# Windowed attention in an eight-core Trainium2 kernel: keys as the stationary operand, whole query strips as the moving one

## The chip, the cores and the metric

One program runs on the 8 cores of a Trainium2 chip, each core on its own half of one of four sequences. The metric is the device time of the slowest core in microseconds (us), the median of several executions. Engines are called as in the profile: PE is TensorE (PEld its weight load), DVE VectorE, ACT ScalarE, POOL GpSimd, SP the engine that issues most DMAs. L12 is line 12 of the kernel.

## The reference

One encoder layer. Both halves of the mix come from one projection of the normed input: an S5 state-space part and a neighbourhood attention on a 64-column grid.

```python
hn = rms_norm(h, norm_pre[i])
u_s, z_s, q, k, v, z_n = jnp.split(hn @ w_in[i], splits, axis=-1)
y_s = s5_bidirectional(u_s, ...)                      # 32 groups of 16 channels
y_s = gelu(y_s); y_s = y_s * sigmoid(y_s @ w_glu + b_glu) * silu(z_s)
y_n = neighborhood_attention_2d(q, k, v, na_rpb[i]) * jax.nn.silu(z_n)
h = h + rms_norm(concat(y_s, y_n) @ w_out[i], norm_post[i])
h = h + sigmoid(h @ w_ple_gate[i]) * rms_norm(p[i] @ w_ple[i], ple_norm[i])
# attention: 8 heads of 64; the query at (row r, column c) sees 8 rows x 16 columns of keys,
# rows clip(r-4, 0, 120) .. +8, columns clip(c-8, 0, 48) .. +16, with a learned relative bias
probs = softmax(scores * 64**-0.5 + bias)
```

## The kernel before

Four phases follow each other, with a barrier of all engines between them. `phase_a` normalises the input and projects u and z_s, and builds the state-space factors. `phase_states` (states stage) computes chunk states for 32 groups and, between them and after them, the "fills": projections of 512 columns into PSUM for k, v, q and z_n, 134 of them, of which 106 (`late`) come after the groups. A fill of q or k is evicted by DVE (`evict_T`, L899, times a row of norms), one of v or z_n by ACT (`evict`, L867 and L873; z_n with Silu). Beside the late fills DVE runs the 128 steps of a recurrence, four small operations each (`step`, L925 to L932), three steps for two fills, so that they end with late fill 86; from step 64 on ACT copies each state to `hist` with two activations. Fills rotate over four PSUM banks.

`phase_attend` (attend stage) runs 32 rounds. A round R takes 128 queries (two grid rows) through 8 heads, and one group g = R of the state-space outputs. For each head, `scores` (L1169) makes five matmuls, each 128 keys by the 128 queries over the 64 channels of the head; ACT takes exp of four tiles (L1111) and of the fifth (L1115); DVE multiplies the 640 columns with a table of exp(bias) (L1229), zero outside the window; `values` (L1181), three heads later, makes five matmuls with the probabilities as the stationary operand and V (64 columns and a column of ones, which gives the softmax's sum) as the moving one, 65 columns each. `heads_out` on DVE divides by the sum and multiplies with silu(z_n), per four heads (L1243, L1245, L1250); PE transposes the result (L1150), ACT copies it (L1131). Between the heads PE does the state-space part: `rotate` twice (L1197, 8 matmuls of 64 columns into bank 5, copied by ACT at head 2 and DVE at head 4, L1123) and `outputs` after head 6 (L1207 to L1216, 17 matmuls of 5,120 columns into bank 6, copied by ACT, L1099). POOL builds two matrices a round for `rotate` (`build_powers`, L601), each when the one four before it was used.

The table of exp(bias) has 5 x 128 columns a head and is the same for rounds 0 to 29. Rounds 30 and 31 have tables of their own, loaded into the same tile by POOL when the last product with the old one is done, and passed through exp on ACT (L1088).

`phase_tail` reads y and the attention output from DRAM and does the rest; it is not touched.

All work is in an order that is written out by hand; engines meet at semaphores, and the order of an engine's queue is that of its program. SP's queue in the attend stage holds the loads of keys, queries and z_n for four rounds at once, the loads of TZ (the Toeplitz factors of one group, 8 DMAs) and the stores.

## Time and profile before

| | |
|---|---|
| three runs | 1602.62, 1604.86, 1604.88 us, median 1604.86 |
| profiled execution | 1604.56 us, slowest core (core 5) spans 1603.0 us; the eight cores 1581.6 to 1603.0 us |
| PE, DVE, ACT, POOL busy | 1229.6, 897.4, 724.4, 464.7 us |
| late fills of the states stage | about 535 to 721 us of the span |
| attend stage | about 724 to 1246 us |
| tail | about 1246 to 1603 us |

Busy time of PE counts modelled ends of pipelined matmuls: a row of five matmuls that starts 0.65 us before the next row occupies PE for 0.65 us, whatever its own duration says. So lengths of work on PE are read here from start to start. The granted clock is TensorE's; 1.00 means 2.4 GHz, 0.50 means 1.2 GHz, and a value between is a mean over the stretch.

### The profile page before, as it was taken

The page shows a single profiled execution, that of the slowest core. Times are in us where ns is not written, and L with a number is a line of the kernel's source. Part 1 is how long each engine was busy: PE and PEld are TensorE (multiplying, and loading weights), DVE is VectorE, ACT ScalarE, POOL GpSimd, SP SyncE. Part 2 cuts the span into 40 slices and gives each one's busy share as a digit, 9 for nine tenths or more (in the row PEclk, how much of TensorE's full clock was granted, in tenths as well). Part 3 has the DMA queues.
Part 4 walks back from the last instruction along what each step waited for, and adds up shares of the span by engine and source line. Part 5 has one row for each costly group of instructions (what it writes and reads, how often), then busy time and mean ns, then how long its engine had stood idle before and what let it go on. Part 6 is the DMA issues. An engine that isn't in the chain of part 4 may idle for free. (4 is left out here: it accounts for less than half of the span.)

```text
span 1603.0 us, 27432 instructions; the slowest of 8 cores (1581.6 to 1603.0 us)
## 1 busy us (share of the span) xinstructions
PE 1229.6 (77%) x8240; PEld 640.8 (40%) x8240; DVE 897.4 (56%) x1694; ACT 724.4 (45%) x1368; POOL 464.7 (29%) x576
## 2 busy tenths in 40 slices
PE   0768999803677999890898888989954269999997
PEld 0233444301344444340555555655632024444443
DVE  4888872203534687730555555555522147888886
ACT  1435232102344227841555454555543536676664
POOL 5233222064878112102222222222211312222321
PEclk9989888755799999995667676666676579999999
DMA  9568565299863456439233523323334994444431
GB/s 159 82 106 133 105 148 88 80 130 109 115 85 74 100 116 117 106 109 170 62 89 88 119 79 86 96 78 91 78 47 56 230 219 135 148 145 151 151 126 79
DMA packets 169744, 179.81 MB, mean 112 GB/s; under 512 B 45033, under 2 KB 150633, under 8 KB 168834
## 3 DMA queue, kind: packets, MB, share of 16 engines
q1 hardware_dynamic: 112578, 134.73, 31.8%
q0 software_dynamic: 57024, 43.34, 21.1%
q8 instruction: 71, 1.16, 0.3%
q14 instruction: 71, 0.58, 0.1%
HBM read 163.04 MB, written 57.24 MB: 137 GB/s over the span
## 5 line engine op out<-in xcount | busy, mean ns | idle before, releaser
L1229 DVE TENSOR_TENSOR sb_PT<-sb_PT,sb_tab 128x640 bf16<-128x640 bf16 (+1 forms) x256 | 157.4, 624 | 264.5 <-ACT sb_PT L1115 219.5
L1111 ACT ACTIVATE sb_PT<-ps 128x512 bf16<-128x512 f32 x256 | 154.5, 604 | 212.8 <-PE ps L1169 212.5
L1169 PE MATMUL ps<-sb_QT,sb_KT 64*128 64x128 bf16 x1264 | 166.7, 262 | 104.5 <-ACT sb_PT L1115 40.3
L601 POOL TENSOR_TENSOR sb_MMr<-sb_II,sb_sc 128x896 bf16<-128x896 bf16 x64 | 113.8, 1784 | 320.6 <-PE ps L1197 320.6
L349 PE MATMUL ps<-sb_xt,sb_wu 128*128 128x512 bf16 x768 | 191.7, 415 | 12.0 <-DVE sb_ut L526 11.9
L1169 PEld LDWEIGHTS ps<-sb_QT,sb_KT 64*128 64x128 bf16 x1264 | 94.4, 111 | 164.0 <-issue 150.1
L349 PEld LDWEIGHTS ps<-sb_xt,sb_wu 128*128 128x128 bf16 x768 | 80.3, 105 | 121.8 <-issue 84.2
L778 PE MATMUL ps<-sb_xn,sb_wq 128*128 128x512 bf16 (+1 forms) x544 | 123.4, 382 | 4.8 <-ACT sb_sv L867 2.4
L601 POOL TENSOR_TENSOR sb_MM<-sb_II,sb_sc 128x896 bf16<-128x896 bf16 x64 | 108.8, 1740 | 49.8 <-PE ps L814 49.8
L1498 PE MATMUL ps<-sb_wout,sb_msT 128*128 128x512 bf16 x512 | 118.5, 385 | 4.9 <-DMA sb_wout<-w_out 3.0
L1498 PE MATMUL ps<-sb_wgate,sb_h1T 128*128 128x512 bf16 x512 | 118.5, 386 | 4.2 <-DMA sb_wgate<-w_gate 2.9
L782 PE MATMUL ps<-sb_wq,sb_xn 128*128 128x512 bf16 x528 | 119.0, 379 | 2.6 <-DVE sb_sg L899 2.6
L255 POOL DMA_DIRECT2D sb_xt<-xT x128 | 68.0, 594 | 143.5 <-PE ps L349 143.5
L1181 PE MATMUL ps<-sb_V,sb_PT 128*128 128x65 bf16 x1264 | 99.9, 221 | 2.7 <-DVE sb_PT L1229 1.0
L1337 POOL TENSOR_SCALAR sb_s<-sb_s 128x1 f32<-128x1 f32 x64 | 26.3, 411 | 240.4 <-ACT sb_sqt L1410 238.0
L908 DVE CAST sb_zb<-ps 128x512 bf16<-128x512 f32 x64 | 41.5, 683 | 96.9 <-DMA sb_npre<-npre 61.4
L1410 ACT ACTIVATE sb_sqt<-ps 128x1024 bf16<-128x1024 f32 x64 | 65.5, 1023 | 55.5 <-PE ps L1498 52.4
L814 PE MATMUL ps<-sb_zb,sb_MM 128*128 128x64 bf16 x672 | 38.6, 202 | 62.9 <-DVE sb_zb L908 56.6
L1209 PE MATMUL ps<-sb_U,sb_TZ 128*128 128x448 bf16 (+6 forms) x224 | 84.7, 402 | 0.0
L899 DVE TENSOR_TENSOR sb_sg<-ps,sb_rsb 128x512 bf16<-128x512 f32 (+1 forms) x68 | 46.0, 676 | 63.2 <-PE ps L778 63.1
L1181 PEld LDWEIGHTS ps<-sb_V,sb_PT 128*128 128x128 bf16 x1264 | 64.7, 112 | 36.7 <-issue 22.6
L778 PEld LDWEIGHTS ps<-sb_xn,sb_wq 128*128 128x128 bf16 x544 | 52.6, 100 | 66.8 <-issue 13.3
(168 smaller groups left out, 2200.3 us busy)
## 6 DMA issues: line engine op xcount, KB each, us to landing
sb_xt<-xT POOLq DMA_DIRECT2D x128, 128.0 KB, 6.8
sb_xr<-x_own SPq DMA_DIRECT2D x32, 512.0 KB, 4.8
out<-sb_et SPq DMA_DIRECT2D x32, 512.0 KB, 2.6
sb_TZ<-kk_d SPq DMA_DIRECT2D x256, 60.0 KB, 2.6
u_d<-sb_ut SPq DMA_DIRECT2D x16, 512.0 KB, 6.1
sb_U<-u_d SPq DMA_DIRECT2D x64, 128.0 KB, 11.7
sb_xn<-xTn POOLq DMA_DIRECT2D x64, 128.0 KB, 7.0
v_d<-sb_sv SPq DMA_DIRECT2D x34, 130.0 KB, 1.9
```

The lines of the kernel that those rows point to most:

```text
L255: d_xt[n % 3].start(q.dma_start(out=xt[n % 3][:, kt, :], in_=xsrc[:, kt, n * 512:(n + 1) * 512]))
L349: ins = q.matmul(B.f32(k), lhsT=wu[:, kt, c0 + ct * 128:c0 + (ct + 1) * 128], rhs=x[:, kt, :], start=(kt == 0), stop=(kt == 7))
L601: return q.tensor_tensor(out=MM[:].rearrange("p k (w c) -> p k w c", w=2), in0=II[:].rearrange("p (w c) -> p w c", w=2).unsqueeze(1).broad ...
L778: ins = q.matmul(B.f32(f)[:, 0:w], lhsT=wq[:, kt, w0 + i * 128:w0 + (i + 1) * 128], rhs=x[:, kt, 0:w], start=(kt == 0), stop=(kt == 7))
L782: ins = q.matmul(B.f32(f), lhsT=x[:, kt, t0:t0 + 128], rhs=wq[:, kt, w0:w0 + 512], start=(kt == 0), stop=(kt == 7))
L1111: B.emptied(k, q.activation(out=PT[h % 4][:, 0:4, :], in_=B.f32(k).rearrange("p (a b) -> p a b", a=4), func=AF.Exp))
L1169: ins = q.matmul(B.f32(k)[:, (n % 4) * 128:(n % 4 + 1) * 128], lhsT=KT[lo, hp, third * 512 + pt * 128:third * 512 + (pt + 1) * 128], rhs=Q ...
L1181: ins = q.matmul(B.f32(k)[:, (h % 4) * 65:(h % 4) * 65 + 65], lhsT=PT[h % 4][:, n, :], rhs=V[:, third * 4 + pt, h, :], start=(n == 0), sto ...
L1209: q.matmul(y[:, :, dl * 8:64], lhsT=tz[:, (7 + dl) * 128:(8 + dl) * 128], rhs=u[:, :, 0:64 - dl * 8], start=False, stop=False)
L1229: q.tensor_tensor(out=PT[h % 4][:, 0:n, :], in0=PT[h % 4][:, 0:n, :], in1=tab[:, h * 5:h * 5 + n, :], op=ALU.mult).then_inc(s_prob, 1)
L1410: q.activation(out=sq[:], in_=B.two((nm, R)), func=AF.Square, accum_out=x[:, 2 * k:2 * k + 1]).then_inc(s_sq, 1)
L1498: ins = q.matmul(B.two(k)[:, cs], lhsT=lhsT[:, kt, :], rhs=w[:, kt, cs], start=(kt == 0), stop=(kt == n - 1))
```

## The change

**Attention.** The work is cut by keys. Keys are stored in four strips of 16 columns, so that 128 keys are 8 grid rows of one strip. All queries that see them lie in 16 rows (8 at the two ends) and 24 or 32 columns. One fill (`Fill`, `score_fills`) is one matmul of scores with these 128 keys stationary and 512 or 384 queries moving, one exp, one product with a table (two where key block 7 is cut), and two matmuls of values: V of the keys beside 64 columns of ones is the stationary operand, and the probabilities move. The output of a head pair p, head e and block of 8 query rows gathers in one PSUM bank over all strips of two key blocks, the numerator in 64 partitions and the sum, repeated, in the other 64; a matmul with zeros opens the bank. There are 4 x 9 x 2 key blocks, 256 fills, 8 fills to a group g of the state-space part. ACT takes Ln of the sums (`logs`), then Exp of minus that; DVE multiplies with silu(z_n) and twice with PSUM (`heads_out`), and no transpose is left, since the output is already channels by tokens.

**Banks.** Scores use banks 0 and 1, the sums banks 3 to 7; both `rotate` products of a group and its `outputs` share bank 2. Both copies of `rotate` are DVE's. The `outputs` are cut in three parts, behind fills 5, 6 and 7.

**Tables.** One table of exp(bias) rows is made in the states stage (`gt`, exp on ACT at g = 8), stored to DRAM and read back shifted for each pair by 40 DMAs; rounds with tables of their own are gone. Keys, queries and V of a head pair are loaded at once, with 34 DMAs.

**States stage.** z_n is made transposed like q, evicted by DVE with L899's form, and ACT applies Silu in SBUF one fill later.

```diff
@@ phase_states
+                if g == 8:
+                    d_gt.wait(e, 0)
+                    q.activation(out=gt[:], in_=gt[:], func=AF.Exp).then_inc(s_gt, 1)
...
-                if nm not in ("q", "k"):
+                if nm == "v":
                     return
                 B.wait_full(e, f)
...
+        def silu(e, q, f):
+
+            if f[0] == "zn":
+                B.wait_read(e, f)
+                s = sg[ng[f] % 8]
+                q.activation(out=s[:], in_=s[:], func=AF.Silu).then_inc(s_silu, 1)
@@ phase_attend: banks
+        for f in range(NF + LAG):
+            if f < NF:
+                B.take(("s", f), f % 2)
+                g, r = f // 8, f % 8
+                if r == 1:
+                    B.take(("rot", g, 0), 2)
+                if r == 3:
+                    B.take(("rot", g, 1), 2)
+                if r == 5:
+                    B.take(("y", g), 2)
+            v = f - LAG
+            if v >= 0 and fills[v].b <= 7 and first_of[(fills[v].p, fills[v].b, fills[v].e)] == v:
+                B.take(("acc", fills[v].p, fills[v].e, fills[v].b), 3 + n_acc % 5)
+                n_acc += 1
@@ SP
+        def load_pair(e, q, p):
...
+            d.start(q.dma_start(out=KT[p % 2][:], in_=dr["k_d"][p]))
+            d.start(q.dma_start(out=QT[p % 2], in_=dr["q_d"][p]))
+            vs = vdv.rearrange("(r a k) e -> k r a e", a=4, k=16)
+            for kr in range(8):
+                nb = 9 if kr < 4 else 8
+                for a in range(4):
+                    d.start(q.dma_start(out=V[p % 2][kr * 16:kr * 16 + 16, a:4 * (nb - 1) + a + 1:4, :],
+                                        in_=vs[:, kr:8 * (nb - 1) + kr + 1:8, a, 192 * p:192 * p + 192]))
@@ ACT
+            for f in range(NF + LAG + 2):
+                if f < NF:
...
+                    B.emptied(k, q.activation(out=PT[f % 8][0:F.K, 0:F.n], in_=B.f32(k)[0:F.K, 0:F.n], func=AF.Exp))
+                if f - LAG - 1 in closing:
+                    logs(e, q, *closing[f - LAG - 1])
+                if f >= 8 and f % 8 == 0:
+                    k = ("y", f // 8 - 1)
+                    B.wait_full(e, k)
+                    B.emptied(k, q.activation(out=U[:, f // 8 - 1, :], in_=B.f32(k), func=AF.Copy))
@@ PE
+            for f in range(NF + LAG):
+                if f < NF:
+                    scores(e, q, f)
+                if f >= LAG:
+                    values(e, q, f - LAG)
+                if f < NF:
+                    g, r = f // 8, f % 8
+                    if r in (1, 3):
+                        rotate(e, q, g, r // 2)
+                    if r >= 5:
+                        outputs(e, q, g, r - 5)
@@ DVE
+            for f in range(NF + LAG + 3):
+                if f < NF:
+                    biased(e, q, f)
+                if f < NF and f % 8 in (2, 4):
+                    rotated(e, q, f // 8, f % 8 // 2 - 1)
+                if f - LAG - 2 in closing and closing[f - LAG - 2][1] == 1:
+                    heads_out(e, q, closing[f - LAG - 2][0], closing[f - LAG - 2][2])
```

How the change moves instructions. First PE's queue in the attend stage, before, from the product of head 3 to the start of the outputs of a round (L1169 scores, L1181 values, L1197 rotate, L1150 transposes, L1207 outputs):

```order
L1169 MATMUL ps<-sb_QT,sb_KT 128x128 x5
L1181 MATMUL ps<-sb_V,sb_PT 128x65 x5
L1197 MATMUL ps<-sb_ST,sb_MMr 128x8x8 x7
L1197 MATMUL ps<-sb_ST,sb_identM 128x8x8
L1169 MATMUL ps<-sb_QT,sb_KT 128x128 x5
L1181 MATMUL ps<-sb_V,sb_PT 128x65 x5
L1150 MATMUL ps<-sb_identM,sb_mixt 128x128 x4
L1169 MATMUL ps<-sb_QT,sb_KT 128x128 x5
L1181 MATMUL ps<-sb_V,sb_PT 128x65 x5
L1169 MATMUL ps<-sb_QT,sb_KT 128x128 x5
L1181 MATMUL ps<-sb_V,sb_PT 128x65 x5
L1207 MATMUL ps<-sb_U,sb_TZ 128x512
```

The same stretch of the changed kernel, from fill 2 of a group to the start of its outputs (L1203 scores, with the queries in the tile BT; L1221 values; L1214 the zeros; L1247 rotate; L1259 outputs):

```order
L1203 MATMUL ps<-sb_BT,sb_KT 128x512
L1221 MATMUL ps<-sb_PT,sb_V 128x8x24 x2
L1203 MATMUL ps<-sb_BT,sb_KT 128x384
L1214 MATMUL ps<-sb_zero 128x512
L1221 MATMUL ps<-sb_PT,sb_V 128x8x24 x2
L1247 MATMUL ps<-sb_ST,sb_MMr 128x8x8 x7
L1247 MATMUL ps<-sb_ST,sb_identM 128x8x8
L1203 MATMUL ps<-sb_BT,sb_KT 128x384
L1221 MATMUL ps<-sb_PT,sb_V 128x8x32 x2
L1203 MATMUL ps<-sb_BT,sb_KT 128x512
L1221 MATMUL ps<-sb_PT,sb_V 128x8x32 x2
L1259 MATMUL ps<-sb_U,sb_TZ 128x512
```

Five matmuls of scores have become one and five of values two; between the second rotate and the outputs stand two fills, where three heads stood.

DVE's queue over one round before (L1229 products, L1123 the copy of rotate, the rest `heads_out`):

```order
L1243 RECIPROCAL sb_rden<-ps 128x4
L1245 TENSOR_TENSOR sb_wt<-sb_zn,sb_rden 128x256
L1250 TENSOR_TENSOR sb_mixt<-ps,sb_wt 128x256
L1229 TENSOR_TENSOR sb_PT<-sb_PT,sb_tab 128x640 x2
L1123 CAST sb_sx<-ps 128x512
```

and of the changed kernel from the end of one block to the second copy of rotate (L1304 products, L1312 copies, L1319 and L1326 `heads_out`):

```order
L1319 TENSOR_TENSOR sb_wt<-sb_rec,sb_zn 128x512
L1326 TENSOR_TENSOR sb_mixT<-ps,sb_wt 64x512 x2
L1304 TENSOR_TENSOR sb_PT<-sb_PT,sb_tabI 128x512 x2
L1312 CAST sb_sx<-ps 128x512
L1304 TENSOR_TENSOR sb_PT<-sb_PT,sb_tabI 128x384 x2
L1312 CAST sb_sx<-ps 128x512
```

Both copies of rotate now stand on DVE, and the first one stands behind `heads_out` and two products.

SP's queue at the start of the attend stage, before:

```order
L1054 DMA sb_KT<-k_d 128x4x256
L1057 DMA sb_V<-v_d 128x2x520
L1054 DMA sb_KT<-k_d 128x4x512
L1057 DMA sb_V<-v_d 128x4x520
L1066 DMA sb_QT<-q_d 128x4x512
L1067 DMA sb_zn<-zn_d 128x4x512
L1071 DMA sb_TZ<-kk_d 16x1920 x32
```

and after the change (BT holds the queries; the rows from L1117 on go on with the tables of the pair, 40 in all):

```order
L1132 DMA sb_TZ<-kk_d 16x2x1920 x8
L1096 DMA sb_KT<-k_d 128x4352
L1097 DMA sb_BT<-q_d 128x4096
L1102 DMA sb_V<-v_d 16x9x192 x16
L1102 DMA sb_V<-v_d 16x8x192 x16
L1117 DMA sb_tabI<-g_d 16x4x512 [waits n_zero]
```

Ahead of the first product stood six DMAs on SP and four on POOL; now 82 stand on SP.

## Rows read from the trace of the kernel before

**Rows 1.** Stretches of core 5: us, busy time of each engine, granted clock, DMA share, GB/s
```profile
535.00:691.00 156.00, 148.52 (x679) 65.05 (x678) 124.51 (x538) 87.93 (x169) 21.27 (x40) 1.00 0.55 112
765.00:1165.00 400.00, 357.01 (x3313) 229.42 (x3312) 220.59 (x428) 205.29 (x538) 99.86 (x56) 0.66 0.33 85
1179.00:1236.00 57.00, 21.32 (x196) 13.48 (x192) 11.22 (x31) 20.23 (x24) 12.82 (x11) 0.58 0.48 47
```

**Rows 2.** Timeline, 1000 to 1014 us: start, duration, engine, line, operation, count
```profile
1001.91 0.71 PE L1169 MATMUL ps<-sb_QT,sb_KT 64*128 64x128 bf16 x5
1002.56 0.46 PE L1181 MATMUL ps<-sb_V,sb_PT 128*128 128x65 bf16 x5
1002.95 0.89 PE L1169 MATMUL ps<-sb_QT,sb_KT 64*128 64x128 bf16 x5
...
1005.34 1.97 DVE L1229 TENSOR_TENSOR sb_PT<-sb_PT,sb_tab 128x640 bf16<-128x640 bf16 x2
...
1008.31 0.62 PE L1207 MATMUL ps<-sb_U,sb_TZ 128*128 128x512 bf16 x1
...
1011.73 0.66 PE L1216 MATMUL ps<-sb_sx,sb_CfS 128*128 128x512 bf16 x2
1012.32 0.45 PE L1169 MATMUL ps<-sb_QT,sb_KT 64*128 64x128 bf16 x5
```

**Rows 3.** Timeline of PE, a later round at 2.4 GHz, outputs and next scores
```profile
1174.83 0.38 PE L1207 MATMUL ps<-sb_U,sb_TZ 128*128 128x512 bf16 x1
...
1177.10 0.45 PE L1169 MATMUL ps<-sb_QT,sb_KT 64*128 64x128 bf16 x5
```

**Rows 4.** Groups of 765 to 1165 us by form: count, busy, mean ns, idle before
```profile
L1229 DVE TENSOR_TENSOR sb_PT<-sb_PT,sb_tab 128x640 bf16<-128x640 bf16 x228 | 144.4, 643 | 164.6 <-ACT sb_PT L1115 164.4 <-issue 0.2
L1111 ACT ACTIVATE sb_PT<-ps 128x512 bf16<-128x512 f32 x227 | 137.3, 605 | 193.1 <-PE ps L1169 192.8 <-issue 0.2
L601 POOL TENSOR_TENSOR sb_MMr<-sb_II,sb_sc 128x896 bf16<-128x896 bf16 x56 | 100.1, 1787 | 293.7 <-PE ps L1197 293.7
...
L1250 DVE TENSOR_TENSOR sb_mixt<-ps,sb_wt 128x256 bf16<-128x256 f32 x57 | 24.2, 425 | 7.8 <-DVE sb_wt L1245 4.7
...
L1123 DVE CAST sb_sx<-ps 128x512 bf16<-128x512 f32 x29 | 19.7, 679 | 0.0
```

**Rows 5.** Waits, 765 to 1165 us: total us, times, longest
```profile
PE ps L1150 <- DVE sb_mixt L1250: 14.0, 12, 2.2
```

**Rows 6.** Waits, 1176 to 1240 us
```profile
PE ps L1169 <- ACT sb_PT L1111: 34.8, 2, 17.9
```

**Rows 7.** Timeline, the start and the end of the attend stage, and SP within it
```profile
724.27 0.37 SPq L1054 DMA_DIRECT2D sb_KT<-k_d  x1
...
755.91 4.47 ACT L1088 ACTIVATE sb_tab<-sb_tab 128x5120 bf16<-128x5120 bf16 x1
...
761.21 0.49 DVE L1229 TENSOR_TENSOR sb_PT<-sb_PT,sb_tab 128x640 bf16<-128x640 bf16 x1 [46.89 <-ACT sb_PT L1115]
...
855.66 3.53 SPq L1071 DMA_DIRECT2D sb_TZ<-kk_d  x8
...
1235.73 0.59 ACT L1099 ACTIVATE sb_U<-ps 128x512 bf16<-128x512 f32 x1
1236.39 4.96 SPq L1077 DMA_DIRECT2D y_d<-sb_U  x8
```

**Rows 8.** ACT groups of the first 400 us, by form
```profile
L300 ACT ACTIVATE sb_lnb<-ps,sb_epsA 128x512 f32<-128x512 f32 x16 | 11.0, 687 | 67.9 <-PE ps L339 67.9
L307 ACT ACTIVATE sb_rsb<-sb_lnb 128x512 f32<-128x512 f32 x16 | 10.1, 630 | 1.5
...
L300 ACT ACT_TABLE_LOAD x1 | 1.3, 1283 | 3.8 <-PE ps L339 3.8
```

**Rows 9.** Timeline of DVE: the first operation of three steps, and the last step
```profile
601.75 0.22 DVE L925 TENSOR_TENSOR sb_T<-sb_S,sb_AB 64x64 f32<-64x64 f32 x1
...
602.76 0.22 DVE L925 TENSOR_TENSOR sb_T<-sb_S,sb_AB 64x64 f32<-64x64 f32 x1
...
604.29 0.21 DVE L925 TENSOR_TENSOR sb_T<-sb_S,sb_AB 64x64 f32<-64x64 f32 x1
...
691.19 0.23 DVE L932 TENSOR_TENSOR sb_S<-sb_T 128x64 f32<-128x64 f32 x1 [0.17 <-DVE sb_T L928]
```

More of the change, by code:

```diff
@@ new lines, in phase_attend @@
+        ydv = dr["y_d"].rearrange("(g h) j c -> j h g c", h=16)
+        gdv = dr["g_d"]
+        vdv = dr["v_d"].rearrange("t p e -> (t p) e")
+        fills = score_fills()
+        NF = len(fills)
+        LAG = 3
+        N_KQV = 2 + 8 * 4
+        N_TAB = 2 * (8 + 4 + 8)
+        closing = {f: (F.p, F.e, F.b - 1) for f, F in enumerate(fills) if F.last and F.b >= 1}
+        first_of = {(F.p, F.b, F.e): f for f, F in reversed(list(enumerate(fills)))}
+        pv_count = [sum(F.b <= 7 or not F.last for F in fills[:f + 1]) for f in range(NF)]
@@ new lines, in logs @@
+        def logs(e, q, p, h, blk):
+            n = 8 * p + blk
+            k = ("acc", p, h, blk)
+            B.wait_full(e, k)
+            r = rec[n % 2]
+            if n >= 2:
+                e.wait_ge(s_wt, n - 1)
+            own, other = (slice(0, 64), slice(64, 128)) if h == 0 else (slice(64, 128), slice(0, 64))
+            ln = e.step(q.activation(out=r[own], in_=B.f32(k)[other], func=AF.Ln))
+            if h == 1:
+                e.wait_ge(e.sem, ln)
+                q.activation(out=r[:], in_=r[:], func=AF.Exp, scale=-1.0).then_inc(s_rec, 1)
@@ new lines, in values @@
+        def values(e, q, f):
+            F = fills[f]
+            if F.b <= 7 and first_of[(F.p, F.b, F.e)] == f:
+                k = ("acc", F.p, F.e, F.b)
+                B.wait_empty(e, k)
+                q.matmul(B.f32(k), lhsT=zero[:, 0:128], rhs=zero[:], start=True, stop=False)
+            e.wait_ge(s_prob, f + 1)
+            for i, (a, at, blk0, nblk) in enumerate(F.parts):
+                w = STRIPW[a]
+                for b in range(nblk):
+                    k = ("acc", F.p, F.e, blk0 + b)
+                    done = F.last and blk0 + b == F.b - 1 and i == len(F.parts) - 1
+                    ins = q.matmul(B.f32(k).rearrange("p (r c) -> p r c", c=64)[:, :, STRIP0[a]:STRIP0[a] + w],
+                                   lhsT=V[F.p % 2][0:F.K, 4 * F.b + a, 64 * F.e:64 * F.e + 128],
+                                   rhs=PT[f % 8][0:F.K, at + 8 * w * b:at + 8 * w * (b + 1)].rearrange("p (r c) -> p r c", c=w),
+                                   start=False, stop=done)
+                    if done:
+                        B.filled(k, ins)
+            if F.b <= 7 or not F.last:
+                ins.then_inc(s_pv, 1)
@@ L1185, in values, with wait_values @@
+        def wait_values(e, f):
+            F = fills[f]
+            if F.b == 8 and F.last:
+                B.wait_full(e, ("acc", F.p, F.e, 7))
             else:
-                ins.then_inc(s_pv, 1)
+                e.wait_ge(s_pv, pv_count[f])
         def rotate(e, q, g, d):
```

517 lines of the change are left out of this document (232 added, 285 removed).

## Prediction

> **What bounds the kernel now.** I read the stretches first, then the timeline of one round, then its waits. In the late fills of the states stage PE is busy 148.5 of 156 us at full clock while DVE is busy 124.5 us in small dependent pieces: two engines at their limit together [rows 1]. In the attend stage PE is busy 357 of 400 us, at a mean granted clock of 0.66 [rows 1]. The timeline shows what this means. At 1.2 GHz a head costs 1.04 us on PE (scores 0.65, values 0.39, from start to start) and the outputs 4.01 us, and the clock has risen by their end: the same five scores have a duration of 0.71 us before them and 0.45 us behind [rows 2]. From 1002.95 to 1008.31 PE hardly waits. 227 exps of four tiles in 400 us are 8 to a round, so a round lasts 400 x 8 / 227 = 14.1 us by the records, 13.7 us with the 29 copies of `rotate` on DVE, one a round; some records are missing, and I use 13.7 [rows 4]. A round at 1.2 GHz is 8 x 1.04 + 4.0 + about 1.5 for rotates and transposes = 13.8 us of PE. So the bound is PE at its lower clock. The two last rounds have tables of their own: PE waits 34.8 us for them [rows 6], and is busy 21 of 57 us [rows 1]. The stage's loop runs from the first product at 761.2 to the end of the last copy of y at 1236.3, 475.1 us, with SP issuing the first load at 724.3 [rows 7].
>
> **PE's work in the changed stage.** A group (8 fills) moves 3,584 columns of scores, 3,584 of values, 1,024 of zeros, 1,024 of rotates, 5,120 of outputs: 14,336, against 5,120 + 2,600 + 512 + 1,024 + 5,120 = 14,376 before. No columns are saved; what goes is the cost of short matmuls. Five scores of 128 columns took 0.65 us where 640 columns at 1.2 GHz are 0.53, five values 0.39 where 325 columns are 0.27 [rows 2]. I price the new ones at columns over clock: 512 are 0.43 us at 1.2 GHz and 0.21 at 2.4, 384 are 0.32 and 0.16; outputs as measured, 4.0 and 2.27 [rows 2, 3]; a rotate 0.5 and 0.4. A group is then 12.2 us of PE at 1.2 GHz, 6.7 at 2.4.
>
> Values now write rows of 24 or 32 columns with gaps between them. The outputs already write pieces as short as 8 columns with gaps, and their 5,120 columns take 2.27 us, 0.44 ns a column where 2.4 GHz allows 0.42 [rows 3]. So I add nothing for it. The Trainium skill ("PSUM — Partial Sum Buffer", Specifications) says that any non-contiguous access pattern slows matmuls significantly. By that page the values would be dearer; this trace disagrees with its 0.44 ns. What it would do here is a rival below.
>
> **The chain that replaces it.** Both rotates and y share bank 2, so a group is a ring: copy of y, rotate 0, copy on DVE, rotate 1, copy on DVE, outputs, copy of y. At 1.2 GHz, from the end of y, with latencies of 0.1 to 0.18 us per hop:
> - Scores 0 are full at 0.5, exp 0 ends at 1.1, the copy of y (0.6, as L1111) at 1.6, rotate 0 starts at 1.75. PE has 1.65 us of fills to do in this time, so it loses 0.1.
> - DVE takes product 0 to 1.5, then `heads_out`: one SBUF product of 512 at about 0.65 and two from PSUM at 0.68 (512 columns from PSUM are L1123's 679 ns; 256 are L1250's 425) [rows 4]. It is done at 3.5. Products 1 and 2 follow at 0.42 each, stretched while POOL builds: two products beside a build took 1.97 us against 0.49 for one at the start [rows 2, 7], and a build is 1.79 us [rows 4]. I take 1.6 for both with the wait between. The copy ends at 5.1, rotate 1 starts at 5.25. PE had work until 4.15: 1.1 us lost.
> - Rotate 1 ends at 5.75, scores 4 at 6.1, exp 4 at 6.9, product 4 at 7.7 beside a build, the copy at 8.3, outputs start at 8.45. PE had work until 7.4: 1.05 us lost.
> - Outputs 4.0 with two fills between their parts (0.79 and 1.11 with the zeros): 5.9 us without a gap. y ends at 14.35.
>
> The same ring at 2.4 GHz: rotate 0 at 2.0 (Ln and Exp of `logs` stand ahead of exp 0 now), rotate 1 at 5.65, outputs at 8.55, and 3.2 us for the last part: 11.75. The faster clock helps only the last part, since the first 8.5 us are DVE's and ACT's. Before, the clock rose at the end of the outputs, between 3.4 and 4.0 us after their start [rows 2]. If it rises as late here, it catches 2 to 2.4 of the 5.9 us and halves them; if it rises a little later, less. So a group is 13.2 to 14.2 us; I take 13.6, which is the old round.
>
> The loop: 31.85 groups (fill 0's product to y of group 31) x 13.6 = 433.2, plus 1.3 for a table load when Ln first comes: 434.5 against 475.1, **-40.6 us**. Of it 35 are the tables' waits, which have no successor.
>
> **The start of the stage.** The first product now needs 82 DMAs of SP's. Eight TZ took 3.53 us (0.44 each), eight y stores 4.96 (0.62 each) [rows 7]. 8 x 0.44 + 1 for keys and queries + 32 x 0.44 to 0.62 + 40 x 0.44 to 0.62 + 5 for landing = 41 to 54 us; before 36.9 from 724.3 to 761.2. **+10** (4 to 17). Behind it the same 74 DMAs for the next pair take 33 to 46 us, ahead of TZ for group 4, which is wanted 63 us after the first product: hidden, and so is each later pair (8 groups are 109 us). DMA share was 0.33 [rows 1]; the new loads about double it.
>
> **The end.** The last block's Ln, Exp, `heads_out` and its store now stand behind the last y, and y's eight stores behind them: 0.6 + 0.7 + 2.0 + 0.6 = **+4**.
>
> **The states stage.** A step takes 1.01 us and one with an eviction 1.53, so an eviction costs DVE 0.52 [rows 9]. The late fills that have steps hold 20 of z_n: +10.4 us on a DVE that needs the whole 156 us up to its last step at 691.2 [rows 1, 9]. PE's fills of that stretch are busy 148.5 us, so up to 7 us could be slack (bounds 3 and 10.4); since the two already end together, **+9**. ACT's exp of 4,352 columns is 3.8 us by L1088's 4.47 for 5,120 [rows 7], in a stretch where POOL sets the pace and can run ahead; with a table load 0 to 5, taken **+3**. The table's load adds 2.2 MB to a start that DMA bounds: 0 to 13, taken **+4**. ACT's Silu from SBUF costs ACT no more than before; the last one adds 0.7. Sum **+16.5**.
>
> **Sum.** 1604.6 (the profiled execution's time; the median of the runs is 0.3 higher) - 40.6 + 10 + 4 + 16.5 = **1594.5 us**.
>
> **Rivals.**
> - The clock stays high. No PE wait of the ring passes 2.3 us, and fills of 384 and 512 columns keep PE busier. For it: in the late fills, with waits of under a microsecond, the clock is 1.00 [rows 1]. Against it: before, the longest wait for DVE was 2.2 us and the clock was still 0.66 [rows 1, 5]. A group of 11.75 gives 374.2 + 1.3 - 475.1 = -99.6, and 1535.5 us. The Trainium skill ("TensorE: Matmul & The Clock Gate", Why this matters for your kernels) says that drops in mid-kernel come from idle gaps between bursts of matmuls; by it short gaps would cost nothing and this rival would hold, while the 0.66 beside gaps of 2.2 us speaks against it.
> - The ring is longer than I think, at the lower clock throughout: `heads_out` ahead of rotate's copy and builds beside the products. At 14.4 a group the loop gives -15.2, and 1620 us; it decides from 13.9 on, where the sum reaches 1604.6. For it: two products beside a build at 1.97 us [rows 2]. Against it: the outputs end at a risen clock already today. This is the slower side.
> - Values pay for gaps in PSUM: twice their 3.0 us at 1.2 GHz makes 16.6 us a group, +55, and 1690 us. Only the rule of the Trainium skill's PSUM page, cited above, speaks for it.
> - Ln and Exp reload ACT's table at each turn: three loads of 1.28 us for each of 32 blocks, 123 us, partly in the ring: about 1700 us. Against it: 16 Ln and 16 Exp in turn had one load [rows 8].
>
> **How the numbers follow.** My case holds 1575 to 1612 with 0.45; the high clock (and all between 12 and 13) 0.20; the long ring 0.29; the two costly ones 0.03 each. The range, 1540 to 1635, leaves out half of the first rival and the two last. A difference of 0.2%, 3.2 us, is about what a measurement of this kernel can tell from none. Faster: 0.36 of my case, 0.20, 0.02 of the long ring = 0.58. Same: 0.09. Slower: 0.33.
>
> **What would show it.** PE's outputs (L1259) start every 13.6 us, each after a wait of about 1 us for DVE's copy (L1312); another wait of about 1 us stands ahead of the second rotate. The granted clock of the stage is 0.6 to 0.7. The last fills end 10 to 20 us later than at 721. The first product comes 45 to 50 us after SP's first load of the stage. PE has no wait of more than 5 us near the end. I am wrong if groups are under 13 us (the clock, or a shorter ring), if POOL does not stretch DVE's products, or if the states stage loses more than 20 us.

## Result and the profile after

The changed kernel takes 1629.7 us (median of its runs; 1605.6 for the kernel before beside them). The ratio is **1.0132, 95% interval 1.009 to 1.0173**: slower by 1.3%, where 1594.5 us (0.7% faster) was forecast. Ratios compare executions in which neither die shows the lower clock that some have; the medians in us are of all executions. The profiled execution has a span of 1633.9 us on core 5, against 1603.0 before. These two lie 30.9 us apart, 7 more than the medians, so the parts below are good to a few us. A first use of the views is to cut this difference where my sum cut it, always on core 5:

| part | before | after | measured | forecast |
|---|---|---|---|---|
| first fill of the states stage | 401.1 | 408.7 | +7.6 | +7 |
| from there to the end of the last fill | 319.3 | 328.5 | +9.2 | +9 |
| SP's first load to the first product | 36.9 | 51.7 | +14.8 | +10 |
| loop, first product to last copy of y | 475.1 | 469.0 | **-6.1** | **-40.6** |
| last copy of y to the tail's first load | 9.9 | 13.6 | +3.7 | +4 |
| tail | 356.8 | 358.2 | +1.4 | 0 |

(Another 0.3 us came between the last fill and SP's first load, where the sum had the last Silu.) Each part but the loop is within 5 us of the sum; 34.5 us are missing in the loop.

The stretches of the late fills and of the loop, columns as in [rows 1]:

```profile
535.00:700.00 165.00, 152.28 (x696) 65.42 (x695) 133.18 (x551) 83.65 (x163) 21.24 (x40) 1.00 0.58 115
800.00:1200.00 400.00, 308.58 (x1624) 127.36 (x1623) 188.88 (x396) 172.46 (x323) 93.04 (x54) 0.71 0.50 93
```

PE is busy 77% of the loop, where it was 89% [rows 1], and its granted clock is 0.71, not lower than before. So it does less, at a slightly better clock, and pauses more. PE's waits from 740 to 1280 us (total, times, longest), and the first outputs of each group:

```profile
PE ps L1247 <- DVE sb_sx L1312: 57.7, 32, 2.4
...
PE ps L1259 <- DVE sb_sx L1312: 29.1, 32, 1.4
...
PE ps L1247 <- ACT sb_U L1163: 15.4, 31, 0.8
```
```profile
L1259 PE MATMUL ps<-sb_U,sb_TZ x32: 584/586/587, 798.4 to 1254.9; 128*128 128x512 bf16 x32
```

31 groups in 456.5 us are **14.72 us each**; the forecast was 13.6. The three waits of the ring are 1.8, 0.9 and 0.5 us in each group (I had 1.1, 1.05 and 0.1). And the first matmul of the outputs has a duration of 584 to 587 ns in all 32 groups, which is 1.2 GHz without exception. One whole group of the timeline, and the outputs of the next, show the ring, PE first and then DVE and POOL:

```profile
841.00 0.59 PE L1259 MATMUL ps<-sb_U,sb_TZ 128*128 128x512 bf16 x1 [0.76 <-DVE sb_sx L1312]
...
845.84 0.60 PE L1269 MATMUL ps<-sb_sx,sb_CfS 128*128 128x512 bf16 x2
846.37 0.33 PE L1203 MATMUL ps<-sb_BT,sb_KT 64*128 64x384 bf16 x1
846.63 0.39 PE L1221 MATMUL ps<-sb_PT,sb_V 128*128 128x256 bf16 x2
846.96 0.39 PE L1203 MATMUL ps<-sb_BT,sb_KT 64*128 64x512 bf16 x1
847.27 0.39 PE L1221 MATMUL ps<-sb_PT,sb_V 128*128 128x256 bf16 x2
...
848.33 0.19 PE L1247 MATMUL ps<-sb_ST,sb_identM 128*128 128x64 bf16 x1 [0.66 <-ACT sb_U L1163]
848.36 0.36 PE L1247 MATMUL ps<-sb_ST,sb_MMr 128*128 128x64 bf16 x7
...
852.07 0.53 PE L1247 MATMUL ps<-sb_ST,sb_MMr 128*128 128x64 bf16 x7 [1.83 <-DVE sb_sx L1312]
...
855.47 0.58 PE L1259 MATMUL ps<-sb_U,sb_TZ 128*128 128x512 bf16 x1 [0.76 <-DVE sb_sx L1312]
...
861.11 0.96 PE L1269 MATMUL ps<-sb_sx,sb_CfS 128*128 128x512 bf16 x2
```
```profile
848.08 0.68 DVE L1319 TENSOR_TENSOR sb_wt<-sb_rec,sb_zn 128x512 bf16<-128x512 f32 x1
848.87 1.41 DVE L1326 TENSOR_TENSOR sb_mixT<-ps,sb_wt 64x512 bf16<-64x512 f32 x2
850.31 0.89 DVE L1304 TENSOR_TENSOR sb_PT<-sb_PT,sb_tabI 128x512 bf16<-128x512 bf16 x2
851.23 0.69 DVE L1312 CAST sb_sx<-ps 128x512 bf16<-128x512 f32 x1
...
853.82 0.90 DVE L1304 TENSOR_TENSOR sb_PT<-sb_PT,sb_tabI 128x384 bf16<-128x384 bf16 x1 [1.64 <-ACT sb_PT L1157]
854.64 0.68 DVE L1312 CAST sb_sx<-ps 128x512 bf16<-128x512 f32 x1
```
```profile
852.80 1.71 POOL L601 TENSOR_TENSOR sb_MMr<-sb_II,sb_sc 128x896 bf16<-128x896 bf16 x1 [2.22 <-PE ps L1247]
```

y is full at about 846.4. From there rotate 0 starts 1.9 us later (forecast 1.75), rotate 1 5.7 (5.25), the outputs 9.1 (8.45). The rotate's seven small matmuls of one form tell the clock: 0.36 us together at 848.36, 0.53 at 852.07. So the clock is still high when PE begins to wait for DVE, falls in or right behind the wait of 1.83 us, and is low for the rest of the ring and for most or all of the outputs: of these two groups the first has its last two matmuls in 0.60 us (2.4 GHz), the second in 0.96 (1.2 GHz but for their end), and the outputs with two fills take 5.4 and 6.6 us. Cut at these two places over the whole loop, a group is **8.79 us of ring** (mean of 31, from the end of L1269 to L1259) **and 5.95 us of outputs** with two fills between (32, from 4.6 to 6.6). I had 8.45 and 5.15.

The start of the stage, on SP, and the first product:

```profile
741.41 3.94 SPq L1132 DMA_DIRECT2D sb_TZ<-kk_d  x8
...
746.32 18.56 SPq L1102 DMA_DIRECT2D sb_V<-v_d  x32
...
789.30 0.58 SPq L1119 DMA_DIRECT2D sb_tab<-g_d  x1
```
```profile
793.08 1.00 DVE L1304 TENSOR_TENSOR sb_PT<-sb_PT,sb_tabI 128x192 bf16<-128x192 bf16 x5 [54.99 <-DMA sb_tab<-g_d]
```

The 82 issues take 48.5 us of the 51.7: 0.58 us for each of V's, 0.62 from start to start for the tables', and 3.2 for the landing.

### The profile page after: what moved, and what is told of

Read it like the earlier page. It is cut to its first block and busy times, and to the rows that moved or that the text cites. A ratio compares the mean times of both kernels' runs of the same rounds, so it can differ in the third digit from the quotient of the medians.

```text
span 1633.9 us, 23103 instructions; the slowest of 8 cores (1612.3 to 1633.9 us)
## 1 busy us (share of the span) xinstructions
PE 1200.5 (73%) x6448; PEld 535.8 (33%) x6448; DVE 898.3 (55%) x1726; ACT 690.4 (42%) x1159; POOL 451.6 (28%) x570
## 5 line engine op out<-in xcount | busy, mean ns | idle before, releaser
L1304 DVE TENSOR_TENSOR sb_PT<-sb_PT,sb_tabI 128x384 bf16<-128x384 bf16 (+4 forms) x256 | 112.3, 451 | 271.2 <-ACT sb_PT L1157 215.3
L1157 ACT ACTIVATE sb_PT<-ps 128x512 bf16<-128x512 f32 (+3 forms) x256 | 136.7, 543 | 283.5 <-PE ps L1203 276.2
L789 PE MATMUL ps<-sb_xn,sb_wq 128*128 128x512 bf16 (+1 forms) x800 | 177.6, 377 | 9.2 <-DVE sb_sg L921 5.0
L1203 PE MATMUL ps<-sb_BT,sb_KT 64*128 64x384 bf16 (+5 forms) x288 | 112.6, 415 | 32.8 <-DMA sb_V<-v_d 31.7
L1221 PE MATMUL ps<-sb_PT,sb_V 128*128 128x192 bf16 (+3 forms) x512 | 113.6, 313 | 20.7 <-DVE sb_PT L1304 20.7
L789 PEld LDWEIGHTS ps<-sb_xn,sb_wq 128*128 128x128 bf16 x800 | 76.0, 98 | 101.5 <-issue 20.4
L921 DVE TENSOR_TENSOR sb_sg<-ps,sb_rsb 128x512 bf16<-128x512 f32 (+1 forms) x100 | 67.8, 681 | 72.5 <-PE ps L789 72.1
L1261 PE MATMUL ps<-sb_U,sb_TZ 128*128 128x448 bf16 (+6 forms) x224 | 86.3, 401 | 0.0
L1263 PE MATMUL ps<-sb_U,sb_TZ 128*128 128x448 bf16 (+6 forms) x224 | 83.0, 398 | 0.0
L678 POOL DMA_DIRECT2D sb_xn<-xTn x72 | 38.6, 596 | 128.7 <-PE ps L789 128.7
L526 DVE TENSOR_TENSOR sb_ut<-ps,sb_rsb 128x512 bf16<-128x512 f32 x64 | 42.7, 689 | 56.8 <-PE ps L349 51.8
## 6 DMA issues: line engine op xcount, KB each, us to landing
sb_U<-u_d SPq DMA_DIRECT2D x64, 128.0 KB, 10.9
```

What stands on the lines that cost most here:

```text
L789: ins = q.matmul(B.f32(f)[:, 0:w], lhsT=wq[:, kt, w0 + i * 128:w0 + (i + 1) * 128], rhs=x[:, kt, 0:w], start=(kt == 0), stop=(kt == 7))
L921: B.emptied(f, q.tensor_tensor(out=out, in0=x, in1=r, op=ALU.mult))
L1157: B.emptied(k, q.activation(out=PT[f % 8][0:F.K, 0:F.n], in_=B.f32(k)[0:F.K, 0:F.n], func=AF.Exp))
L1203: ins = q.matmul(B.f32(k)[0:F.K, at:at + n].rearrange("p (r c) -> p r c", c=STRIPW[a]), lhsT=KT[F.p % 2][lo, k0:k0 + F.K], rhs=QT[F.p % 2] ...
L1221: ins = q.matmul(B.f32(k).rearrange("p (r c) -> p r c", c=64)[:, :, STRIP0[a]:STRIP0[a] + w], lhsT=V[F.p % 2][0:F.K, 4 * F.b + a, 64 * F.e ...
L1261: q.matmul(y[:, :, dl * 8:64], lhsT=tz[:, (7 + dl) * 128:(8 + dl) * 128], rhs=u[:, :, 0:64 - dl * 8], start=False, stop=False)
```

## Experiments

Three theories stood at the start. **A**: the ring through bank 2 sets the group, through the waits seen above. **B**: the group is PE's columns at the clock that is granted, and a wait only fills what a lower clock would take. **C**: DVE's work and its order are the bound in themselves. Times are given as ratios to the kernel before on the same chip, with 95% intervals; the changed kernel's is 1.0132 (1.009 to 1.0173). The runs below were on other chips, where the kernel before takes 1597 to 1600 us in place of 1605.6. The expectations in us start from the changed kernel's 1629.7, so a time below reads some 6 to 9 us low against them. For experiments against each other the ratio counts. A group is the time from the first to the last outputs by 31.

### e1_banks: banks of PSUM dealt out by age

```
-                if r == 1:
-                    B.take(("rot", g, 0), 2)
-                if r == 3:
-                    B.take(("rot", g, 1), 2)
-                if r == 5:
-                    B.take(("y", g), 2)
...
-                B.take(("acc", ...), 3 + n_acc % 5)
+        def take_oldest(key, t):
+            b = min(open_until, key=lambda b: (open_until[b], b))
+            open_until[b] = t
+            B.take(key, b)
```

> The changed kernel, with the banks of PSUM dealt out otherwise: rotates, outputs and accumulators all take the bank that was read longest ago, so the second rotate and the outputs no longer share bank 2 with the first rotate. Theory A (the ring through bank 2 sets the 14.7 us of a group): PE's two waits for the rotated copies, 1.8 and 0.95 us of each group, go; a group is 12.0 to 12.9 us, the loop 58 to 86 us shorter, the time 1545 to 1572. Theory B (the group is PE's columns at its granted clock, and the waits only fill what a lower clock would take): the clock falls to 0.5 to 0.6 throughout, a group still takes 12.2 us at least and more likely 13.5 to 14.5, the time 1595 to 1630. Theory C (DVE's order, heads_out and products beside POOL's builds, is the bound in itself): PE waits as long in other places, for accumulators or for products, and a group stays over 14 us.

Measured: 1548.5 us, **ratio 0.9677 (0.9654 to 0.9701)**. PE's waits from 800 to 1150 us:

```profile
PE ps L1264 <- DMA sb_TZ<-kk_d: 52.4, 3, 18.4
PE ps L1252 <- ACT sb_U L1168: 13.8, 21, 0.7
PE ps L1219 <- DVE sb_mixT L1331: 13.6, 16, 1.2
PE ps L1252 <- DVE sb_mixT L1331: 6.4, 9, 1.8
...
PE ps L1264 <- DVE sb_sx L1317: 0.7, 2, 0.3
```

Both waits for the rotated copies are gone. The outputs run from 778.2 to 1168.6: 12.6 us a group, of which 52.4 us in all are three new waits for TZ, which SP issues behind a pair's 74 loads. Without them a group is 10.9 us: 3.8 less, though the two waits were only 2.7. The outputs with their fills give another 1.5: they take 4.4 us in the mean in place of 5.95, at a granted clock of 0.81 from 800 to 1150. The time lies in the interval given for A, but because two misses cancel: a shorter group than A allowed, and a transfer that none of the theories had. B falls as it stood, since the clock rose. C falls in its size: waits for banks that `heads_out` empties did come (the third and fourth rows), but they are 20 us in 350, 0.7 us a group, where 2.7 had gone.

### e2_heads_late: `heads_out` two fills later

```
-                if f - LAG - 2 in closing and closing[f - LAG - 2][1] == 1:
-                    heads_out(e, q, closing[f - LAG - 2][0], closing[f - LAG - 2][2])
+                if f - LAG - 4 in closing and closing[f - LAG - 4][1] == 1:
+                    heads_out(e, q, closing[f - LAG - 4][0], closing[f - LAG - 4][2])
```

> The changed kernel, with heads_out moved two fills later on DVE: behind the first rotated copy in place of ahead of it. Bank 2 stays shared. Theory A: the first copy comes some 2 us earlier, but heads_out then stands ahead of the second one, so part of it comes back: PE's wait for the second rotate (1.8 us) falls to under 0.5, and that ahead of the outputs rises by 0.3 to 1; a group gains 0.5 to 1.5 us, the time 1582 to 1614. Theory B (PE's columns at the granted clock): the same waits go, but the group does not get shorter by more than 0.3 us: 1620 to 1630. Theory C (DVE as a whole): no change, 1625 to 1635.

Measured: 1669.3 us, **ratio 1.0432 (1.0407 to 1.0458)**; all three expectations missed. Waits from 800 to 1200 us:

```profile
PE ps L1214 <- DVE sb_mixT L1326: 65.3, 18, 3.7
PE ps L1259 <- DVE sb_sx L1312: 21.9, 24, 1.4
PE ps L1247 <- ACT sb_U L1163: 10.7, 25, 0.8
PE ps L1247 <- DVE sb_sx L1312: 10.0, 6, 2.1
```

The wait of the second rotate did shrink, as under A. But `heads_out` also empties the accumulator that the next block's zeros are wanted in, in the same fill as the second rotate, and PE now waits up to 3.7 us for that (65.3 us in 18 waits, where the changed kernel had 1.2 in 5). I had followed one user of the moved work and not the other. A group is 16.3 us.

### e3_start: the first loads over two queues

```
-            load_tz(e, q, 0)
-            load_pair(e, q, 0)
+            load_kq(e, q, 0)
             load_tab(e, q, 0)
+            load_tz(e, q, 0)
             load_tz(e, q, 1)
...
+            load_v(e, q, 0)      (first in ACT's program)
```

> The changed kernel, with the first loads of the stage issued otherwise: V's 32 by ACT's queue, and keys, queries and the tables' 40 ahead of TZ's 8 on SP's. If SP's issue sets the 51.7 us from the first load to the first product (82 DMAs at 0.44 to 0.62 us and their landing), it becomes 30 to 38 us and the time 1614 to 1622. If the transfers themselves set it (DMA was busy for about 39 us of these 52), it becomes 42 to 46 us and the time 1620 to 1626. The loop of groups is unchanged at 14.7 us.

Measured: 1602.1 us, **ratio 1.0019 (1.0003 to 1.0034)**, 1.1% under the changed kernel. From the first load at 728.8 to the first product at 761.0 it is 32.2 us in place of 51.7; the groups stay at 14.7. So SP's issue set the start, and not the transfers. Some 4 us of the gain are TZ's eight loads, which now stand behind the tables. By the ratio the gain is some 18 us, more than the 8 to 16 I gave for the time. The window of 728 to 762 has a DMA share of 1.01, so the transfers are the likely bound now; a third queue was not tried.

### e4_no_builds: without POOL's builds

```
-            for b in range(64):
-                if b >= 4:
-                    B.wait_full(e, ("rot", (b - 4) // 2, b % 2))
+            for b in range(4):
```

> The changed kernel, with POOL building the powers of the first four rotates alone in the attend stage; the others use these again, so their values differ from the reference's. It measures what POOL's builds cost DVE. If they stretch DVE's bf16 products (as two products in 1.97 us beside one did before), the products take 0.49 us throughout, both waits for the rotated copies shrink by 0.5 to 0.8 us, a group is 13.4 to 14.0 us and the time 1590 to 1610 under theory A. If they don't, nothing changes: 1627 to 1633. Under theory B DVE is quicker but PE's group stays at 14.4 or more.

Measured: 1596.2 us, **ratio 0.9977 (0.996 to 0.9993)**; a group is 13.9 us. DVE's products of the changed kernel (first row) and of this one (second): duration min/median/max in ns.

```profile
L1304 DVE TENSOR_TENSOR sb_PT<-sb_PT,sb_tabI x256: 244/384/1207, 793.1 to 1251.3; 128x384 bf16<-128x384 bf16 x56, 128x512 bf16<-128x512 bf16 x48, 128x192 bf16<-128x192 bf16 x8, 128x256 bf16<-128x256 bf16 x8
```
```profile
L1302 DVE TENSOR_TENSOR sb_PT<-sb_PT,sb_tabI x199: 250/359/426, 801.5 to 1149.0; 128x384 bf16<-128x384 bf16 x87, 128x512 bf16<-128x512 bf16 x76, 128x288 bf16<-128x288 bf16 x12, 128x192 bf16<-128x192 bf16 x12
```

No product takes over 0.43 us when POOL is still, and up to 1.21 beside a build. The wait ahead of the outputs falls from 0.9 to 0.3 us (6.7 us in 23 waits), that ahead of the second rotate hardly: there `heads_out` is the longer part. A group loses 0.8 us, though three waits for TZ (9.0 us in all) are in it.

### e6_zn_act: what z_n's evictions cost DVE

```
-                q.activation(out=s[:], in_=s[:], func=AF.Silu).then_inc(s_silu, 1)
+                B.emptied(f, q.activation(out=sg[n % 8][:], in_=B.f32(f), func=AF.Silu))
...
-                if nm == "v":
+                if nm in ("v", "zn"):
                     return        (evict_T, DVE)
```

> The changed kernel, with the gate z_n evicted by ACT alone, its Silu read straight from PSUM, so its multiplication by the RMS scale is left out (the values differ from the reference's in this). It measures what the 36 evictions added to DVE cost in the states stage. If DVE's evictions carry the 9 us of my sum, the late fills end 7 to 10.4 us earlier than at 737.2, and the time is 1617 to 1624. If something else made the stage 16.8 us longer (the start, the transfer of the table), it moves by under 3 us: 1626 to 1632.

Measured: 1607.0 us, **ratio 1.0066 (1.005 to 1.0083)**, 0.66% or some 10.6 us under the changed kernel. On core 0 the fills from the first one's start to the last one's start take 319.5 us (384.4 to 703.9) against 327.0 in the changed kernel (391.3 to 718.3). That is 7.5 us for a term that I had at 9; the other 3 us of the difference are within the two intervals. On the same core the kernel before takes 319.2 us (385.7 to 704.9), so z_n's evictions are nearly all that the change added to the fills.

### e8_rot0_act: the first rotate's copy back on ACT

```
+                if f < NF and f % 8 == 2:
+                    rotated(e, q, f // 8, 0)        (ACT)
...
-                if f < NF and f % 8 in (2, 4):
-                    rotated(e, q, f // 8, f % 8 // 2 - 1)
+                if f < NF and f % 8 == 4:
+                    rotated(e, q, f // 8, 1)        (DVE)
```

> The changed kernel, with the copy of the first rotate done by ACT again, as in the kernel before; all else, bank 2 too, as in the changed kernel. Theory A (the ring through bank 2): the copy no longer waits behind heads_out and two products on DVE, the second rotate's wait of 1.8 us of each group goes, and the outputs' wait of 0.95 stays: a group is 12.6 to 13.4 us and the time 1562 to 1588. If the clock rises with it, as it did when the waits went, up to 1 us less again. Rival (DVE's work in the group is the bound, wherever the copy is): under 0.5 us a group, 1614 to 1630.

Measured: 1579.1 us, **ratio 0.9899 (0.987 to 0.9928)**: 2.3% under the changed kernel by undoing this one part of the change. Waits from 800 to 1200 us:

```profile
PE ps L1261 <- DVE sb_sx L1315: 45.4, 26, 2.1
PE ps L1261 <- DMA sb_TZ<-kk_d: 27.1, 3, 10.6
...
PE ps L1249 <- ACT sb_sx L1315: 4.8, 23, 0.4
```

The second rotate's wait is 0.2 us. Half of its gain moves to the outputs' wait (1.7 us), as DVE is asked for the second copy sooner; and SP's late TZ shows here too. The clock is 0.78, and a group 13.6 us, 12.7 without the waits for TZ. With them it is over the 13.4 I had given, since I had neither TZ nor the longer wait of the outputs.

### e9_filled: work in PE's pauses

```
+                    if f >= 8 and r in (3, 5):
+                        F = fills[f - LAG]
+                        for _ in range(4 if r == 3 else 2):
+                            q.matmul(B.f32(("acc", F.p, F.e, F.b)), lhsT=zero[:, 0:128],
+                                     rhs=zero[:], start=False, stop=False)
                     if r in (1, 3):
                         rotate(e, q, g, r // 2)
```

> The changed kernel, with matmuls of zeros (512 columns, added to an open accumulator, so nothing changes in value) put where PE waits: four ahead of the second rotate's wait and two ahead of the outputs'. They are 3,072 columns more in each group, 1.3 us at 2.4 GHz and 2.6 at 1.2. Theory of the clock (PE's pauses of 1 to 2.4 us in each group let the granted clock fall, and it is low in the outputs because they stand behind two of them): with the pauses filled the outputs run at 2.4 GHz, 6.5 us of them become 3.5 to 5, and in spite of the added work a group is 12.5 to 14.0 us, the time 1565 to 1610. Rival (the clock has nothing to do with the pauses, the ring alone sets the group): the added work lies in the waits and the time is 1627 to 1640, or longer by up to 1 us a group where it doesn't fit.

Measured: 1590.1 us, **ratio 0.9954 (0.9938 to 0.9971)**: 1.8% under the changed kernel, with 3,072 columns more in each group and bank 2 as it was. The stretch of 800 to 1150 us, and a rotate behind a filled pause:

```profile
800.00:1150.00 350.00, 275.08 (x1684) 122.04 (x1683) 182.14 (x380) 165.06 (x309) 87.80 (x51) 0.89 0.48 98
```
```profile
887.99 1.03 PE L1192 MATMUL ps<-sb_zero 128*128 128x512 bf16 x4
890.57 0.36 PE L1251 MATMUL ps<-sb_ST,sb_MMr 128*128 128x64 bf16 x7 [1.55 <-DVE sb_sx L1316]
...
893.78 0.59 PE L1263 MATMUL ps<-sb_U,sb_TZ 128*128 128x512 bf16 x1
...
906.49 0.38 PE L1263 MATMUL ps<-sb_U,sb_TZ 128*128 128x512 bf16 x1 [1.15 <-DVE sb_sx L1316]
```

The granted clock is 0.89 in place of 0.71, this second rotate runs at 2.4 GHz (0.36 us), and a group is 13.75 us. Cut as above, the ring is 8.82 us, so the added work lies in the waits, and the outputs with their fills take 4.94 us in place of 5.95: the whole gain is the clock in the outputs. The mean hides two kinds of group. In 14 of 32 the outputs with their fills take under 3.7 us, all at 2.4 GHz (the one of 906.49), in 11 still over 6 (the one of 893.78). Here PE's pauses cost twice, once as a pause and once by the clock behind them. The Trainium skill ("TensorE: Matmul & The Clock Gate", Why this matters for your kernels) lays drops in mid-kernel to idle gaps between bursts of matmuls. This run agrees on the cause, with 0.89 against 0.71, but not with my reading of that page, by which short gaps would cost nothing: these were 0.5 to 1.8 us in the mean and 2.4 at most.

### e10_old_filled: the same in the kernel before

```
+                    if 1 <= R < 32 and h in (0, 1, 4):
+                        for _ in range((2, 2, 0, 0, 4)[h]):
+                            q.matmul(B.f32(("pv", Rp, hp // 4))[:, 260:512], lhsT=zero[:, 0:128],
+                                     rhs=zero[:, 0:252], start=True, stop=True)
```

> The kernel before the change, with matmuls of zeros put in front of its pauses: two of 252 columns behind each of the first two heads of a round and four ahead of the wait for the transposes, into columns of an open PSUM bank that nothing reads. They are 2,016 columns more in a round, 0.84 us at 2.4 GHz and 1.7 at 1.2. Its granted clock was 0.66 in the stage, and its pauses are shorter than the changed kernel's: 0.35 to 0.42 us (67 of them in 400 us) and up to 2.2 us (12). If pauses of this size are what lowers its clock, the granted clock rises to 0.8 or more as in the filled version of the changed kernel, and a round goes from 13.7 to 11.5 to 13 us: 1530 to 1585. If its clock is low for another reason (PE is busy for 89% of the time there), the added columns cost 0.8 to 1.7 us a round: 1620 to 1655.

Measured: **ratio 1.0121 (1.0079 to 1.0162)**, from two executions, 1615.0 and 1622.8 us. Neither expectation held as a whole: the clock is the first one's, the time the second one's. 765 to 1165 us on core 4, in the kernel before and in this one, and then this one's PE waits:

```profile
765.00:1165.00 400.00, 351.02 (x3294) 229.97 (x3321) 217.77 (x425) 205.36 (x539) 98.00 (x55) 0.66 0.32 85
```
```profile
765.00:1165.00 400.00, 315.58 (x3348) 203.80 (x3374) 220.63 (x404) 196.52 (x513) 95.05 (x53) 0.84 0.32 82
```
```profile
PE ps L1159 <- DVE sb_mixt L1259: 44.8, 25, 1.9
PE ps L1178 <- ACT sb_PT L1118: 26.9, 66, 0.4
```

The clock rises from 0.66 to 0.84, as forecast, so here too it hung on the pauses. But the transposes' wait for `heads_out` triples (13.3 us before on this core, 14.0 on core 5 [rows 5]), PE is busy 316 us in place of 351, and the rounds are longer on every core: 473 to 492 us from first to last outputs, against 459 to 471 in the kernel before. So a faster PE only waits more for DVE and ACT. That their chain is the bound there is an inference; how much of the longer rounds is that chain and how much the added columns, this run doesn't separate.

### e7_spread, e11_spread_filled, e12_earlier: the parts put together

e7 is e1 with e3's start, and a pair's loads in pieces:

```
-                if g % 8 == 1 and g // 8 + 1 < 4:
-                    load_pair(e, q, g // 8 + 1)
-                    load_tab(e, q, g // 8 + 1)
+                if g % 8 >= 1 and g // 8 + 1 < 4:
+                    p, r = g // 8 + 1, g % 8
+                    if r == 1:
+                        load_kq(e, q, p)
+                    load_v(e, q, p, range(2 * r - 2, 2 * r) if r <= 4 else ())
+                    if r >= 4:
+                        load_tab(e, q, p, range(2 * r - 8, 2 * r - 6))
```

> The kernel with the banks dealt out by age (1548.5 us), with the first loads split over two queues as well, and the later pairs' 74 loads issued in pieces of up to 10 over seven groups, in place of all at once ahead of a TZ load. In the kernel with the banks alone PE waited 52.4 us in all for three TZ loads between 800 and 1200. If SP's queue is what made these late, the waits fall to under 10 us in all, and with 15 to 18 us at the start the time is 1478 to 1500. If the transfers' bandwidth made them late, most of the 52 us stay and the time is 1520 to 1535. The group without such waits stays at 10.9 us if its bound is in PE, DVE and banks, as I think.

Measured: 1494.1 us, **ratio 0.9361 (0.9345 to 0.9377)**. One wait of 1.8 us for TZ is left. A group is 11.3 us, 0.4 over the 10.9 I had given; what PE waits for from 800 to 1100 is short:

```profile
PE ps L1264 <- ACT sb_U L1180: 14.0, 21, 0.7
PE ps L1231 <- DVE sb_mixT L1343: 13.6, 16, 1.2
PE ps L1238 <- DVE sb_PT L1321: 10.5, 25, 2.5
```

e11 is e7 with zeros added ahead of the first two of these: `if f >= 8 and r in (1, 2) and F.b <= 7`, one or two matmuls of 512 columns.

> The version with banks by age, split first loads and loads in pieces (1494 us), with matmuls of zeros of 512 columns added ahead of the waits that are left: one ahead of the first rotate's wait for the copy of y (0.7 us) and two ahead of the wait for an accumulator (1.2 us). If the clock, 0.80 to 0.90 there, still falls by these pauses, it rises to 0.9 to 1.0 and the time is 1475 to 1492. If it doesn't, the added 1,536 columns (0.64 to 1.3 us a group) lie in the waits in part only, and the time is 1494 to 1520.

Measured: 1475.0 us, **ratio 0.9221 (0.9198 to 0.9243)**. A group is 10.6 us, and the next pair's tables come late: DVE waits 30.6 us for them in three places. e12 moves the pieces forward, `load_v(..., range(4 * r - 4, 4 * r) if r <= 2 else ())` and the tables at `3 <= r <= 6`.

> The filled version with banks by age (1475 us), with the later pairs' pieces moved forward: V in the first two groups of a pair in place of four, and the tables in groups 3 to 6 in place of 4 to 7. There DVE waited 30.6 us in three places for the next pair's tables, which PE felt as 23.6 us. If their place on SP's queue is what made them late, these waits fall under 8 us and the time is 1450 to 1465. If SP's queue is simply full (a TZ load gets late in their place), the time stays at 1468 to 1480.

Measured: 1456.0 us, **ratio 0.9105 (0.9085 to 0.9124)**. DVE's wait for the tables is 10.5 us, 2.5 over what I had given, and a group is 10.0 us. Its stretch of 800 to 1050 us:

```profile
800.00:1050.00 250.00, 218.18 (x1527) 104.77 (x1551) 183.98 (x371) 159.52 (x298) 85.41 (x50) 0.95 0.74 137
```

At a granted clock of 0.95 PE is busy 87% of the time. This version beats both kernels, the one before by 9%, with the layout of the change and other banks, queues and fillers around it. Of the 10 points gained on the changed kernel, dealing the banks by age alone gave some 4.5 (e1).

## Why the prediction was wrong

**What held.** The states stage: +7.6 and +9.2 us against 7 and 9, and e6 shows the second to be z_n's evictions on DVE (7.5 us on core 0). What made up the 7.6, the exp or the transfer of the table, no run separates. The end, +3.7 against 4. ACT's table was not reloaded: its one load stands at 769.5 us, ahead of the first product, so the 1.3 us that I gave it in the loop were not needed. And the values paid nothing for their gaps in PSUM: two of 256 columns take 0.33 us from 846.63 to the next start, and a score of 512 without gaps 0.31 from 846.96. The rule of the Trainium skill ("PSUM — Partial Sum Buffer", Specifications) that the third rival went by did not show at this size of piece. The start was inside its bounds but was taken too short. I had valued the issues from 0.44 to 0.62 us and took the middle; V's took 0.58 and the tables' 0.62, the upper end, and the term is +14.8.

**The step that failed** is the group of 13.6 us: "So a group is 13.2 to 14.2 us; I take 13.6". It was a chain at 1.2 GHz of 8.45 + 5.9 = 14.35 us, less 0.75 because the clock would rise in the outputs. The runs show 8.79 + 5.95 = 14.74. The time stayed inside the range of 1540 to 1635, but the group is outside its own bounds, and the change went the other way than forecast.

- The larger part, 0.8 us, is in the outputs, and half of it is a gain counted twice. I took "outputs as measured, 4.0" as their price at 1.2 GHz. But 5,120 columns at 1.2 GHz are 4.27 us at least, so the 4.0 of the old round [rows 2] had the clock's rise in it already; then I took off 0.75 for the same rise. An earlier round of the kernel before has no rise in its outputs, and they take 4.39 us to the next scores:

```profile
795.41 0.62 PE L1207 MATMUL ps<-sb_U,sb_TZ 128*128 128x512 bf16 x1
...
798.83 1.04 PE L1216 MATMUL ps<-sb_sx,sb_CfS 128*128 128x512 bf16 x2
799.80 0.64 PE L1169 MATMUL ps<-sb_QT,sb_KT 64*128 64x128 bf16 x5
```

  That is 0.4 counted twice. The second group above has the changed kernel's price almost without a rise, 6.6 us where I had 5.9: beside the 0.4, its two fills take 2.0 in place of 1.9, and the last 0.2 or so is in the outputs, which are now cut in three. From the 6.6 the clock gave back 0.65 in the mean, 0.1 less than I had credited.
- The ring is 0.34 us longer. `heads_out` took 2.2 us for 2.0 and began some 0.2 us later than I had it, so the second rotate starts 5.7 us after y and not 5.25. PE's work ahead of it ran at 2.4 GHz and ended sooner, which makes the wait 1.8 us and not 1.1 but does not lengthen the ring. e8 prices the placing itself: the first copy on DVE behind this work, where ACT had done it, costs 2.3% of the time, more than the whole loss.

31.85 groups of 14.72 in place of 13.6 are 35.7 us; less the 1.3 of the table load they are the 34.5 by which the loop missed, to 0.1. What came was nearest to the second rival, the longer ring (14.4 a group, 1620 us, chance 0.29), with `heads_out` and builds beside the products as its mechanism; e4 gives the builds 0.8 us of a group. Its "lower clock throughout" did not come (the first rotate is at 2.4 GHz, and the outputs rise at their end), and it too was priced with the outputs too short.

**The high clock**, my first rival, was turned down for a reason that the runs reverse. I held the 0.66 beside pauses of 2.2 us against a clock that stays high [rows 1, 5]; but it was 0.66 because of its pauses, as e10 shows (0.84 with them filled). With its pauses this ring does not hold a high clock. Filled (e9) it reached 0.89 and 13.75 us a group, not the 11.75 of the rival; with most of the pauses gone (e1) it had 0.81 and 10.9 us, and then the DMA queue's order cost 1.7 us a group more.

**On the kernel before** I wrote that the bound was PE at its lower clock. e10 raised the clock and the rounds did not shorten, so PE's clock was not the only bound. I had also taken 13.7 us for its round against the 14.1 that the exps gave. From the outputs' starts on core 5 the first 28 rounds are 14.1 us each, so a group of the changed kernel is 0.6 us longer than the round it replaces, and the tables' waits that went (34.8 us) hid this in the loop.

**Slips in the working** that the forecast does not hang on: PE's own work of a group is 11.8 and 6.5 us by the prices given, not 12.2 and 6.7. The terms of the states stage make 16.7 and not 16.5. The 1.6 us "for both" products have to hold the copy behind them too, for the copy to end at 5.1; so read they held, with 0.9 and 0.7.

**Not tried:** the start of the stage with part of the 82 loads ahead of the states stage's end, and the builds of POOL moved beside work of ACT alone.
